# Expert weights of a mixture-of-experts layer: chunks of one k tile by all 2048 gate/up columns, in four PSUM banks, and four down chunks together

**Profile.** The page is one execution under the profiler, slowest core; times in us unless marked ns, Lnnn a source line. Parts: engine busy times, 40 slices in busy tenths (PEclk is TensorE's granted clock), DMA queues, the critical chain, the costliest instruction groups (busy, mean ns, idle before and its releaser), DMA issues.

```text
span 2141.2 us, 25265 instructions
## 1 busy us (share of the span) xinstructions
PE 1882.7 (88%) x8384; PEld 1450.0 (68%) x8384; DVE 1542.8 (72%) x2069; ACT 1159.0 (54%) x1233; POOL 151.6 (7%) x182
## 2 busy tenths in 40 slices
PE   4898988777899995599999999999999999999980
PEld 3675564344688885477777777777777777777760
DVE  5423387566743337488889898988989898898976
ACT  3223324333653213367777777777777776777750
POOL 7100000000000002200000000000000000000003
PEclk9889999889999995799999999999999999999995
DMA  6631212002032344499999999999999999999935
GB/s 197 248 136 40 79 50 108 1 1 79 1 118 79 130 162 158 165 352 357 368 362 371 360 368 363 356 369 362 370 361 365 357 372 362 360 371 355 378 120 207
DMA packets 152548, 520.24 MB, mean 243 GB/s; under 512 B 12314, under 2 KB 17594, under 8 KB 151504
## 3 DMA queue, kind: packets, MB, share of 16 engines
q1 hardware_dynamic: 134208, 454.65, 58.2%
q0 software_dynamic: 13392, 46.96, 6.3%
q10 hardware_dynamic: 4896, 17.96, 2.1%
HBM read 490.63 MB, written 34.15 MB: 245 GB/s over the span
## 4 chain that ended last, share of the span: by engine, by line
PE 48%; issue 3%; DVE 3%; ACT 3%; DMA 0%; POOL 0%; DVEq 0%; ACTq 0%; POOLq 0%
PE psum L988 44%; ACT wh L1233 3%; PE psum L994 1%; PE psum L976 1%; DVE xgl L1582 1%; PE psum L969 1%; DVE arena L1639 1%; DVE wl L1578 1%; DMA arena<-y_d,slot_i 0%; DVE arena L1646 0%; ACT ptb L1297 0%; DMA y_d<-arena 0%; POOL arena L681 0%; DVE stat L1318 0%; DVE stat L1320 0%
## 5 line engine op out<-in xcount | busy, mean ns | idle before, releaser
L1578 DVE TENSOR_TENSOR wl<-arena,wh 128x2048 fp32r<-128x2048 f32 x384 | 873.4, 2289 | 118.6 <-ACT wh L1233 116.7
L1233 ACT ACTIVATE wh<-arena 128x2048 fp32r<-128x2048 f32 x384 | 736.2, 1919 | 328.2 <-PE psum L988 306.8
L988 PE MATMUL psum<-wh,xgh 128*128 128x512 f32 x1024 | 335.5, 409 | 0.0
L988 PE MATMUL psum<-wl,xgh 128*128 128x512 f32 x1024 | 317.0, 391 | 0.0
L988 PE MATMUL psum<-wh,xgl 128*128 128x512 f32 x1024 | 316.3, 390 | 0.0
L988 PEld LDWEIGHTS psum<-wl,xgh 128*128 128x128 f32 x1024 | 192.5, 188 | 42.0
L988 PEld LDWEIGHTS psum<-wh,xgl 128*128 128x128 f32 x1024 | 192.5, 188 | 41.5
L988 PEld LDWEIGHTS psum<-wh,xgh 128*128 128x128 f32 x1024 | 188.5, 189 | 39.7
L988 PE MATMUL psum<-wh,hTh 128*128 128x512 f32 x512 | 167.3, 408 | 1.5 <-DVE hTl L1587 1.5
L988 PE MATMUL psum<-wl,hTh 128*128 128x512 f32 x512 | 158.3, 390 | 0.0
L988 PE MATMUL psum<-wh,hTl 128*128 128x512 f32 x512 | 158.0, 390 | 0.0
(11 more groups left out here) (256 smaller groups left out, 2731.0 us busy)
## 6 DMA issues: line engine op xcount, KB each, us to landing
arena<-in_w_gate_up_dram SPq DMA_DIRECT2D x256, 1024.0 KB, 7.0
arena<-in_w_down_dram SPq DMA_DIRECT2D x128, 1024.0 KB, 6.8
arena<-in_w_in_dram SPq DMA_DIRECT2D x14, 2048.0 KB, 7.8
y_d<-arena ACTq DMA_DIRECT2D x32, 512.0 KB, 7.4
y_d<-arena POOLq DMA_DIRECT2D x6, 1024.0 KB, 10.5
skew_d<-rv_d POOLq DMA_DIRECT2D x1, 5120.0 KB, 24.5
arena<-skew_d POOLq DMA_DIRECT2D x2, 2048.0 KB, 10.0
arena<-in_w_branch_diff_dram SPq DMA_DIRECT2D x2, 2048.0 KB, 8.8
```

Of the source, the lines that this page charges most:

```text
L988: ins = pe.matmul(bank[b + q], x[:, k0 + k, :], w[:, k, q * 512:(q + 1) * 512], start=(first and k == 0 and x is xh and w is h), stop=(las ...
L1233: act.activation(wh[slot_of(i, pos, NSP)], raw[r], ACT.Copy).then_inc(wh_ready, 1)
L1578: dve.tensor_tensor(wl[r], raw[r], wh[slot_of(i, pos, NSP)].bitcast(F32), ALU.subtract).then_inc(wl_ready, 1)
```

**Starting point.**

- median of 3 runs: 2142.96 us (2139.82 to 2143.98)
- the profiled execution's own time: 2142.95 us
- its span: 2141.2 us
- TensorE busy: 1882.7 us (88%)
- VectorE busy: 1542.8 us (72%)
- ScalarE busy: 1159.0 us (54%)
- moved by DMA: 520.24 MB, mean 243 GB/s

**Task.**

```python
logits = (xf @ w_router + b_router)
top_vals, top_idx = lax.top_k(logits, 4)
gates = jax.nn.softmax(top_vals, axis=-1)
...
xb = x_pad[row_tok].reshape(nblk, 128, D)      # rows gathered by expert, blocks of 128
def expert_block(args):
    xi, e = args
    gu = xi @ w_gu[e] + b_gu[e]                # 1024 -> 2048, gate and up interleaved
    gate = jnp.minimum(gu[:, 0::2], 7.0)
    up = jnp.clip(gu[:, 1::2], -7.0, 7.0)
    glu = gate * jax.nn.sigmoid(gate * 1.702)
    return ((up + 1.0) * glu) @ w_down[e] + b_down[e]
yb = lax.map(expert_block, (xb, blk_exp))
out = zeros.at[row_tok].add(yb * row_w[:, None])
```

**Modification.** A gate/up chunk is now one k tile by all 2048 columns, and eight follow each other into banks 0 to 3. Behind them stand four down chunks, all of the preceding block. The activation of both halves comes in one piece behind the eighth chunk. Turned gathered rows use banks 6 and 7, a group of four in each, and turned hidden rows use the same two banks in between. Each partition of a chunk is now one run of 8 KB in memory instead of two of 4 KB; for the down weights this puts rows 2p and 2p+1 on partition p, so the hidden rows are turned with a stride of two. Block 0 has eight chunks, every other block twelve, and the last four down chunks stand behind the last block. The output of a block is stored two blocks later in ScalarE's program.

```diff
--- before.py
+++ after.py
@@ -176,8 +176,8 @@
         raw = [area(at, 8) for at in raw_at]
         wl = [parts_at(f"wl{i}", at, 8) for i, at in enumerate(raw_at)]
         wh = [parts_at(f"wh{i}", at, 8) for i, at in enumerate(wh_at)]
-        sg, up, act_t = (area(64 + 2 * i, 2) for i in range(3))
-        ybuf = area(72, 4)
+        sg_h, up, act_t = [area(64 + 2 * i, 2) for i in range(2)], area(68, 2), area(70, 4)
+        ybuf = area(160, 4)
         xg = area(176, 4)
         xgh, xgl, hTh, hTl = (tiles(parts_at(n, 180 + 4 * i, 4), KD) for i, n in enumerate(("xgh", "xgl", "hTh", "hTl")))
         NYG = 4
@@ -453,19 +453,20 @@
         def before_of(i, pos):
 
             if isinstance(i, int) and i == 0:
-                return pos if pos < 4 else pos - 2
-            return i * NCH + (pos - 2)
+                return pos
+            return i * NCH + (pos - 4)
 
         def slot_of(i, pos, ring):
 
-            if isinstance(i, int) and i == 0 and pos < 4:
+            if isinstance(i, int) and i == 0:
                 return pos % ring
-            return (pos - 2) % ring
+            return (pos - 4) % ring
 
         def all_blocks(eng, one):
 
             one(0)
-            with eng.Fori(1, NE) as i:
+            one(1)
+            with eng.Fori(2, NE) as i:
                 one(i)
             eng.wait_ge(evals_ready, 2)
             n_extra = eng.value_load(nextra_i[0:1, 0:1], min_val=0, max_val=NX)
@@ -523,27 +524,23 @@
 
             filled(sp, LAST["bs1"])
 
-            gu_v = a["w_gate_up"][0].rearrange("e (c k p) n -> e c p k n", p=P, k=2)
-            dn_v = a["w_down"][0].rearrange("e (c k p) n -> e c p k n", p=P, k=2)
+            gu_v = a["w_gate_up"][0].rearrange("e (k p) n -> e k p n", p=P)
+            dn_v = a["w_down"][0].rearrange("e (c p k) n -> e c p (k n)", p=P, k=2)
 
             def load_chunk(i, pos, src):
                 n = before_of(i, pos)
                 ge(sp, e_used, n + (1 - NRAW))
                 r = slot_of(i, pos, NRAW)
-                sp.dma_start(raw[r].rearrange("p (k n) -> p k n", k=2), src).then_inc(raw_in[r], 16)
+                sp.dma_start(raw[r], src).then_inc(raw_in[r], 16)
 
             def load_expert(i, e, e_last):
-                for c in range(4):
-                    load_chunk(i, c, gu_v[e, c][:, :, 0:D])
+                for c in range(KD):
+                    if e_last is None and c == 6:
+                        filled(sp, LAST["wo1"])
+                    load_chunk(i, c, gu_v[e, c])
                 if e_last is not None:
-                    for c in range(2):
...
+                    for c in range(4):
+                        load_chunk(i, KD + c, dn_v[e_last, c])
 
             def expert_at(i):
                 return sp.value_load(evals_i[0:1, bass.ds(i, 1)], min_val=0, max_val=NE - 1)
@@ -558,8 +555,8 @@
                 with sp.Fori(0, n_extra) as j:
                     load_expert(j + NE, expert_at(j + NE), expert_at(j + (NE - 1)))
             e_last = expert_at(n_extra + (NE - 1))
-            for c in range(2):
-                load_chunk(n_extra + NE, c, dn_v[e_last, 2 + c])
+            for c in range(4):
+                load_chunk(n_extra + NE, c, dn_v[e_last, c])
             for t in range(NT):
                 sp.wait_ge(o_ready, t + 1)
                 sp.dma_start(out[0, t * P:(t + 1) * P, :], outb[t]).then_inc(out_done, 16)
@@ -649,6 +646,15 @@
 
                 pool.tensor_tensor(carrier[:, 1:2], carrier[:, 0:1], carrier[:, 0:1], ALU.add).then_inc(carried, 1)
 
+            def rows_turned(i):
+
+                if isinstance(i, int):
+                    n = max(1, 2 * i - 2)
+                else:
+                    n = i * 2 - 2
+                for g in range(2):
+                    pool.wait_ge(full[6 + g], n + base_use[6 + g])
+
             def gather_block(i, first=False):
 
                 if not first:
@@ -657,12 +663,13 @@
                 pool.wait_ge(ids_in, i * 16 + 16)
                 if not first:
                     pool.wait_ge(carried, i)
-                    pool.wait_ge(full[7], i * 2 + base_use[7])
+                    rows_turned(i)
                 settle()
                 pool.indirect_dma_start(xg, None, hn_d, bass.IndirectOffsetOnAxis(ap=ids[:, 0:1], axis=0)).then_inc(xg_in, 16)
 
             gather_block(0, first=True)
-            with pool.Fori(1, NE + 1) as i:
+            gather_block(1)
+            with pool.Fori(2, NE + 1) as i:
                 gather_block(i)
             pool.wait_ge(evals_ready, 2)
             n_extra = pool.value_load(nextra_i[0:1, 0:1], min_val=0, max_val=NX)
@@ -959,83 +966,89 @@
             for b in (1, 3, 5):
                 pe.wait_ge(free[b], base_use[b])
 
-            def turn_rows(i, g):
...
+            def rows_use(i):
+
+                return max(0, 2 * i - 1) if isinstance(i, int) else i * 2 - 1
+
+            def turn_rows(i):
+
+                pe.wait_ge(xg_in, i * 16 + 16)
+                for g in range(2):
+                    ge(pe, free[6 + g], rows_use(i) + base_use[6 + g])
+                    for k in range(4):
+                        c = (4 * g + k) * P
+                        ins = pe.transpose(bank[6 + g][:, k * P:(k + 1) * P], xg[:, c:c + P], ident)
+                    ins.then_inc(full[6 + g], 1)
+
+            def turn_hidden(i):
+                for half in range(2):
+                    pe.wait_ge(act_ready, i * 2 + (half + 1))
+                    pe.wait_ge(free[6 + half], i * 2 + (base_use[6 + half] + 2))
+                    for k in range(4):
+                        hid = act_t[:, half * 512 + (k // 2) * 256:half * 512 + (k // 2) * 256 + 256].rearrange("p (n two) -> p n two", two=2)
+                        ins = pe.transpose(bank[6 + half][:, k * P:(k + 1) * P], hid[:, :, k % 2], ident)
+                    ins.then_inc(full[6 + half], 1)
+
+            def gate_up(i, c):
+                if c == 0:
+                    for b in range(0, 4, 2):
+                        pe.wait_ge(free[b], i + base_use[b])
+                if c % 4 == 0:
+                    g = c // 4
+                    pe.wait_ge(free[6 + g], rows_use(i) + (base_use[6 + g] + 1))
+                if c == KD - 1:
+                    pe.wait_ge(ohe_ready, i + 1)
+                    for q in range(4):
+                        pe.matmul(bank[q], ohe[:, :], bparts[:, q * 512:(q + 1) * 512], start=False, stop=False)
+                pe.wait_ge(wl_ready, before_of(i, c) + 1)
+                h, l = wh[slot_of(i, c, NSP)], wl[slot_of(i, c, NRAW)]
+                for x, w in ((xgh, h), (xgh, l), (xgl, h)):
+                    for q in range(4):
+                        ins = pe.matmul(bank[q], x[:, c, :], w[:, q * 512:(q + 1) * 512],
+                                        start=(c == 0 and x is xgh and w is h), stop=(c == KD - 1 and x is xgl))
+                ins.then_inc(e_used, 1)
+
+            def down_bias(i):
+                pe.wait_ge(free[4], i + base_use[4])
+                for q in range(2):
+                    pe.matmul(bank[4 + q], ohe[:, :], bparts[:, 2 * D + q * 512:2 * D + (q + 1) * 512], start=True, stop=False)
+
+            def down(i, c, at, pos):
+                if c % 2 == 0:
+                    pe.wait_ge(free[6 + c // 2], i * 2 + (base_use[6 + c // 2] + 3))
+                pe.wait_ge(wl_ready, before_of(at, pos) + 1)
+                h = wh[slot_of(at, pos, NSP)].rearrange("p (k n) -> p k n", k=2)
+                l = wl[slot_of(at, pos, NRAW)].rearrange("p (k n) -> p k n", k=2)
                 for k in range(2):
-                    for x, w in ((xh, h), (xh, l), (xl, h)):
+                    for x, w in ((hTh, h), (hTh, l), (hTl, h)):
                         for q in range(2):
-                            ins = pe.matmul(bank[b + q], x[:, k0 + k, :], w[:, k, q * 512:(q + 1) * 512],
-                                            start=(first and k == 0 and x is xh and w is h), stop=(last and k == 1 and x is xl))
+                            ins = pe.matmul(bank[4 + q], x[:, 2 * c + k, :], w[:, k, q * 512:(q + 1) * 512],
+                                            start=False, stop=(c == 3 and k == 1 and x is hTl))
                 ins.then_inc(e_used, 1)
 
-            def bias_rows(c0, b, start):
...
             def expert_block(i):
-                first = isinstance(i, int)
-                gate_up(i, 0, 0)
-                gate_up(i, 0, 1)
+                first = isinstance(i, int) and i == 0
+                gate_up(i, 0)
                 if not first:
-                    turn_hidden(i - 1, 1)
...
+                    turn_hidden(i - 1)
+                for c in range(1, KD):
+                    if c == 4 and not first:
+                        down_bias(i - 1)
+                    gate_up(i, c)
+                if first:
+                    turn_rows(i + 1)
+                else:
+                    down(i - 1, 0, i, 8)
+                    turn_rows(i + 1)
+                    for c in range(1, 4):
```

(204 more changed lines are left out.)

**Forecast.** The prediction took TensorE to set the pace in the expert stage. From 2143 us it took off 39 for the removed wait and added 4, 7 and 3, giving 2118 us, range 2105 to 2145 us.

**Outcome.** Faster: a run takes 1.6% less time than it did.

The changed kernel takes 2107.31 us (median of 4 runs, 2106.1 to 2109.71) against 2142.84 us before (4 runs): 35.5 us less, a ratio of 0.9838 with a 95% interval of 0.9821 to 0.9855.

A forecast was written before the change was run, and what follows sets the result against it.

The forecast's parts named there:

- the gain: Expert stage: removing the transposes' wait for bank 7, 13.2 us in each 400 of about 1,190 us, gives -39 us.
- an allowance of 4 us: Block's edge: the activation in one piece fits VectorE's time with 0.5 to 0.8 us to spare; +4 us allowed in all.
- the cost at the start: Block 0 has no down chunks behind it, so TensorE waits for the activation and one split chunk: about +7 us.
- TensorE sets the pace, and almost all its idle time is one wait for the rows: Expert stage, 1400 to 1600 us: TensorE busy 193.41 of 200 us; transposes of gathered rows wait 13.2 us in 400 us.
- the second bank takes the wait away: Transposes of gathered rows: with turned rows in banks 6 and 7, the second group needs no emptying first; -39 us.
- the strongest way to a slower kernel: VectorE falls behind at the block's edge: 1.4 us stall in each of 32 blocks, 2157 us; slower overall given 0.10.
- The cost at the end: End of the expert stage: hidden rows are split behind a further chunk and a store, about +3 us.
- 8 KB runs are worth nothing: Weight loads: about 376 GB/s needed instead of 364, one stretch shows 417, so longer runs gain nothing in themselves.

**Why the prediction was right, and where its sum was off.**

The forecast was 2118 us, between 2105 and 2145, and the kernel took 2107.31 us, near the fast end. The forecast gain was 25 us and the measured one 35.5 us. The mechanism came true, and three terms of the sum were off: the gain by 9 us, an allowance of 4 us that wasn't used, and the cost at the start by 2.6 us the other way.

**The main cause.** The change made the kernel 35.5 us faster because TensorE no longer waits, once in each block of 128 rows, for VectorE to split the turned gathered rows. That wait, of the transposes of these rows for the one PSUM bank 7, was 42.8 us in 32 blocks, and it is absent after. A block went from 37.45 to 35.92 us. Without the wait the expert stage is 47.8 us shorter; the changed kernel pays 12.9 us of that back at the stage's start and end. With the old order of chunks kept and only the rows' share of ScalarE's and VectorE's programs put one chunk earlier, the kernel took 2093.66 us; with the old order and a second PSUM bank for the rows, 2094.45 us. Either alone removes the wait (the first leaves 1.4 us of it, ahead of block 0). In the changed kernel, the same share put one chunk later brought a wait back in every block and took 2127.07 us. Each of these changed one thing, so the cause is shown and not only argued.

**The step "TensorE sets the pace, and almost all its idle time is one wait for the rows" held.** Before, it was busy 193.41 of 200 us. After, TensorE is busy 200.00 of 200 us.

**The gain was sized too small: -39 us forecast, about -48 us real.** With the old order, one bank and the rows split one chunk earlier the kernel is 49 us faster than before, and its expert stage, from the first product to the end of the last, is 881.12 to 2035.65 us, 1154.5 us, against 882.00 to 2084.34, 1202.3 us: 47.8 us. Two things were missing. The wait is 41.4 us without the one ahead of block 0, and 39 was an extrapolation from 13.2 us in a stretch of 400 us. And behind each wait the four transposes took 0.66 us instead of 0.44, 0.22 us in 31 blocks or 6.8 us, which a row of idle time doesn't hold; the difference of two periods, or the chain, does.

**The step "the second bank takes the wait away" was too narrow.** It was named as the mechanism. With the old order one bank is enough when the two engines that empty it come to it in time: so it was in the kernel of 2093.66 us. In the old program ScalarE reached the rows behind the leading part of chunk 1, and VectorE behind its rest: 1.92 and 2.29 us in series, starting when TensorE freed the buffer. TensorE, with one down chunk of 2.75 us to do in the meantime, was back after about 3.6 us and waited 1.3 us. The changed order, though, has both groups of transposes in one row, 1411.65 to 1412.52, and VectorE has split the first group only at about 1418.7. With one bank the second group, due at about 1412.1, would have to wait some 6.6 us in every block; this is an estimate from these times. So the second bank does its work in the order that was chosen, but no run had this order with one bank.

**The 4 us allowed for a VectorE that falls behind were not spent.** The forecast gave it 0.5 to 0.8 us to spare at the edge of a block. It has about 2. A wait for VectorE is absent from 1400 to 1800 us. VectorE's timeline in the changed kernel (start us, us, what; the eighth gate/up chunk ends at 1408.93):

```profile
1407.29 2.29 DVE L1594 TENSOR_TENSOR wl<-arena,wh 128x2048 fp32r<-128x2048 f32 x1 [0.42 <-ACT wh L1246]
...
1413.02 0.69 DVE L1620 SCALAR_TENSOR_TENSOR arena<-arena 128x512 f32<-128x512 f32 x1
1413.63 4.49 DVE L1594 TENSOR_TENSOR wl<-arena,wh 128x2048 fp32r<-128x2048 f32 x2
1418.03 1.28 DVE L1599 TENSOR_TENSOR xgl<-psum,xgh 128x512 fp32r<-128x512 f32 x2
```

The chunk ahead of the activation is done 0.65 us after the eighth chunk, not 1.5. The rest of the last down chunk is ready at about 1415.9, and TensorE comes to it at about 1418.0. The first rows are split at about 1418.7 and TensorE asks for them at 1420.71, when its third down chunk in a row ends. What the forecast called the strongest way to a slower kernel, a VectorE that falls behind at the block's edge, can happen: with the rows split one chunk later that margin was used up, each block took 0.63 us longer (the forecast said 1.4 us), and the kernel 19.8 us. Its figure of 2157 us for that case adds up only if 32 stalls of 1.4 us equal the 39 us taken off; by its own terms, 2143 - 39 + 7 + 3 + 44.8, it is 2159 us.

**The cost at the start was sized too small: +7 us forecast, 9.6 us real.** In block 0 no down chunks follow the gate/up chunks, so TensorE waits 6.9 us for the activation and the next chunk, as forecast. But it comes back at the lower clock, granted 0.50 from 915 to 920 us:

```profile
914.18 0.61 DVE xgl L1599
914.79 0.25 issue
915.03 5.46 PE psum L1007 x12
```

Twelve products took 5.46 us there and 2.73 us in the steady blocks: 2.7 us more.

**The cost at the end, +3 us, was about right.** Waits of 2.45, 0.93 and 0.77 us stand ahead of the last down chunks, against 1.14 and 1.50 us before: 1.5 us more. The 48 last products take 12.55 us where four chunks take 10.9 us in the steady blocks (2.72 and 8.18 us), at a clock of 0.50 from 2037 to 2040 us. Before, the last 24 took 5.76 us, 0.3 us more than in a steady block, at 1.00. That makes 1.3 us more.

Together: the changed kernel's expert stage lasts 1167.4 us (882.37 to 2049.79), 12.9 us longer than with the old order and no wait. The parts above, 6.9, 2.7, 1.5 and 1.3 us, are 12.4 of it. -47.8 + 12.9 = -34.9 us, and measured were -35.5 us.

**The step "8 KB runs are worth nothing" held.** Splitting every load of the weights in the changed kernel into two with runs of 4 KB gave 2107.58 us against 2107.31 us.

**What to carry to other kernels.**

When one engine sets the pace and still idles a little once in each turn of a loop, follow the chain at that point before changing the tiling. Here the late engines stood behind a long operation in their own programs, and exchanging two lines on each of them gained 49 us, while the large change gained 35.5 us and paid 12.9 us back where its longer pipeline fills and drains. Size such a gain by the whole length of a block against the sum of its pieces where they run without a wait, and not by the idle time alone: work behind a wait also ran slower here, four transposes in 0.66 us instead of 0.44.

**What the runs showed of the hardware.**

After 6.9 us of idleness TensorE came back at the lower of its two clocks, 1.2 GHz. The same happened near the end, behind waits of 0.93, 0.77 and 2.45 us that follow each other with little work between them. The windows of the changed kernel:

```profile
915.00:920.00 5.00, 4.97 (x12) 3.93 (x13) 5.00 (x4) 1.54 (x1) 0.00 (x0) 0.50 0.02 3
920.00:925.00 5.00, 5.00 (x26) 4.17 (x25) 4.44 (x3) 3.46 (x4) 0.00 (x0) 0.94 0.59 210
...
2037.00:2040.00 3.00, 2.74 (x7) 2.17 (x8) 0.71 (x2) 0.00 (x0) 0.00 (x0) 0.50 0.00 0
```

The granted clock is 0.50 from 915 to 920 us, and 0.94 in the next 5 us; the 1.3 us waits of the old kernel left it at 1.00. The Trainium skill, "TensorE: Matmul & The Clock Gate", in the section on the clock gate, says that half rate is the state of an idle array and that sustained work brings the full rate. The rows above agree.

At the full clock too, work behind a wait took longer than the same work without one: four transposes 0.66 us instead of 0.44 behind waits of 1.3 us, and twelve products 3.02 us instead of 2.73 behind waits of 0.34 us.

All transfers of the changed kernel together, weights, gathered rows and stores, ran at 378 GB/s over 200 us, with runs of 8 KB and, in the split version, with runs of 4 KB. The Trainium skill, "DMA: Bandwidth & Descriptors", Specifications, gives about 358 GB/s of HBM bandwidth for each core, which it works out as 716 GB/s of a stack divided by two cores. This kernel runs on one core, and its 378 GB/s are above that share. At 358 GB/s, the 13.6 MB that a block moves (378 GB/s in 35.92 us) would take 37.9 us, an estimate from that page's figure.
